# A transformer-layer kernel: the recurrent branch's merge gate computed during the recurrence, its output projection among the attention units

## What was changed

Gate groups 0 to 7 move from behind every third attention unit to between each "mod" and "modT" of the recurrence stage. Their tanh goes straight to `merged`, which now lies on the memory of `x`. "ornn" 0 to 5 move into the attention, behind units 10, 12, 14, 18, 20 and 22; 6 and 7 stay behind it. The chunks of the ring are ordered and placed for that, with an explicit slot for fourteen of them, and the splits are put beside other groups. As `x` is overwritten, it is fetched a second time (1.5 MB), into `x2`, on the queue of the weights ahead of the first chunk of `w_out`; the second norm's output and the experts' buffers change places accordingly.

```diff
+ORNN_AT = (10, 12, 14, 18, 20, 22)
...
     plan = [("mod", c) for c in range(4)]
     plan += [("xrnn", 0), ("xrnn", 1), ("qlat", 0), ("kvlat", 0)]
-    plan += [("mod", c) for c in range(4, 12)]
+    plan += [("gate", 0)] + [("mod", c) for c in range(4, 9)] + [("gate", 1)] + [("mod", c) for c in range(9, 12)]
     plan += [("uq", 0), ("ukv", 0), ("grnn", 0), ("grnn", 1)]
-    plan += [("gate", 0), ("gate", 1), ("ornn", 0), ("ornn", 1), ("gate", 2), ("gate", 3), ("omla", 0)]
+    plan += [("ornn", 0), ("ornn", 1), ("gate", 2), ("gate", 3), ("omla", 0)]
...
-            g += [("mod", 4 + n // 2, "act"), ("modT", 4 + n // 2, "dve")]
+            g += [("mod", 4 + n // 2, "act"), ("gate", n // 2, "act"), ("modT", 4 + n // 2, "dve")]
...
-        if i % 3 == 2 and i // 3 < 8:
-
-            g += [("gate", i // 3, "act")]
-    for c in range(2):
-        g += [("ornn", 4 * c + b, "dve") for b in range(4)]
+        if i in ORNN_AT:
+
+            g += [("ornn", ORNN_AT.index(i), "dve")]
+    g += [("ornn", b, "dve") for b in range(len(ORNN_AT), 8)]
...
-    plan = spread("y", [("score", i) for i in (0, 2, 4, 6)]) + spread(("ornn", 0), [("score", i) for i in (9, 12, 15, 18)])
-    plan += spread("hT", [("ornn", b) for b in range(4)]) + spread(("ornn", 1), [("ornn", b) for b in range(4)])
-    plan += spread("yatt", [("ornn", b) for b in range(4, 8)]) + spread(("gate", 2), [("ornn", b) for b in range(4, 8)])
+    plan = spread("y", [("score", i) for i in (0, 1, 2, 3)]) + spread(("ornn", 0), [("score", i) for i in (4, 5, 6, 7)])
+    plan += spread(("ornn", 1), [("score", i) for i in (10, 12, 13, 14)])
+    plan += spread(("gate", 2), [("ornn", b) for b in (4, 4, 5, 5)])
+    plan += spread("hT", [("ornn", b) for b in (6, 6, 7, 7)]) + spread("yatt", [("gate", 8), ("gate", 8), ("gate", 9), ("gate", 9)])
...
+CHUNK_SLOTS = {("gate", 0): 0, ("mod", 4): 1, ("mod", 5): 2, ("mod", 6): 3, ("mod", 7): 1, ("mod", 8): 2, ("gate", 1): 3,
+               ("mod", 9): 1, ("mod", 10): 2, ("mod", 11): 0, ("uq", 0): 1, ("ukv", 0): 2, ("grnn", 0): 0, ("grnn", 1): 3}
...
-        merged = view(at_kl, KT, NTOK)
+        merged = view(at_x, KT, NTOK)
+        x2 = view(at_hT, NT, D)
+        h2T = view(at_x, KT, NTOK)
...
+                if (kind, c) == ("wout", 0):
+                    sp.wait_ge(filled, done("gate", 15))
+                    sp.dma_start(x2[:, 0, :], io["x_prompt"][0]).then_inc(x_in, 16)
+                    sp.dma_start(x2[:, 1:3, :], io["x_sample"][0].rearrange("(t p) n -> p t n", p=P)).then_inc(x_in, 16)
...
                 elif kind == "gate":
                     if which == 0:
-                        act.wait_ge(filled, done("lru", (15, 1)))
-                        act.wait_ge(lru_done, 8)
-                    if which >= 8:
-                        act.wait_ge(*out_of("ornn", which - 8))
-                    act.activation(gbuf[:, which % 8, :], b[:, 0:NTOK], ACT.Tanh, scale=0.5).then_inc(freed["act"], 1)
+                        act.wait_ge(xs_ready, NT)
+                    act.activation((merged if which < 8 else gbuf)[:, which % 8, :], b[:, 0:NTOK], ACT.Tanh, scale=0.5).then_inc(freed["act"], 1)
...
                 elif kind == "ornn":
-                    if which == 0:
-                        dve.wait_ge(filled, done("score", len(UNITS) - 1))
                     dve.wait_ge(*out_of("gate", which))
-                    stt(merged[:, which, :], gbuf[:, which, :], 1.0, b[:, 0:NTOK], ALU.add, ALU.mult).then_inc(freed["dve"], 1)
+                    stt(merged[:, which, :], merged[:, which, :], 1.0, b[:, 0:NTOK], ALU.add, ALU.mult).then_inc(freed["dve"], 1)
```

More of the change, by code:

```diff
@@ L352, in hybrid_step @@
         twice = rounded("twice", after(NT * 2 * T, moe_end), NT, 2 * T)
-        at[0] = at_hT
-        hid = view(after(HID, at_xc), HID)[T:2 * T]
-        heT = view(after(HB * T, at_xc), HB, T)
+        at[0] = at_x
+        hid = view(after(HID, at_hT), HID)[T:2 * T]
+        heT = view(after(HB * T, at_hT), HB, T)
         S = []
         for u in range(2):
-            full = nc.alloc_sbuf_tensor_at(f"S{u}", [P, NT * QUAD * T], F32R, offset=BASE + 4 * after(NT * QUAD * T, at_xc))
+            full = nc.alloc_sbuf_tensor_at(f"S{u}", [P, NT * QUAD * T], F32R, offset=BASE + 4 * after(NT * QUAD * T, at_hT))
             S.append(full[:, :].rearrange("p (t u s) -> p t u s", t=NT, u=QUAD))
[L360 to L364, removed]
+        SWT = [rounded("SWT1", after(NTOK + 2, at_hT), NTOK + 2)]
+        pos_more = view(after(MORE * NT, at_hT), MORE, NT)
+        comb_more = rounded("comb_more", after(MORE * NT * 2, at_hT), MORE, NT * 2)
+        wcur = rounded("wcur", after(NT * 2, at_hT), NT, 2)
+        chosen = view(after(MORE * NE, at_hT), MORE, NE)
         at[0] = extra_at + 2 * SLOT
@@ L378, in slot_of @@
         def slot_of(key):
-            return SPLIT_SLOTS[key][0] if key in SPLIT_SLOTS else chunk_no[key] % RING
+            if key in SPLIT_SLOTS:
+                return SPLIT_SLOTS[key][0]
+            return CHUNK_SLOTS[key] if key in CHUNK_SLOTS else chunk_no[key] % RING
         def chunk_ap(key):
@@ L760, in _ @@
                     for f in range(4):
-                        act.activation(hT[:, f, t * P:t * P + P], b[:, f * P:f * P + P], ACT.Identity, scale=scale2[:, f, min(t, 1):min(t, 1) + 1],
+                        act.activation(h2T[:, f, t * P:t * P + P], b[:, f * P:f * P + P], ACT.Identity, scale=scale2[:, f, min(t, 1):min(t, 1) + 1],
                                        bias=mcol[:, SH2 + f, min(t, 1):min(t, 1) + 1]).then_inc(h2T_low if f < 3 else freed["act"], 1)
@@ L777, in _ @@
                     act.wait_ge(filled, done("ornn", 7))
-                    act.activation(xs[:, t, :], x[:, t, :], ACT.Square, accum_out=ss[:, 9 + t:10 + t]).then_inc(sumsq, 1)
+                    act.activation(xs[:, t, :], x2[:, t, :], ACT.Square, accum_out=ss[:, 9 + t:10 + t]).then_inc(sumsq, 1)
                     act.wait_ge(sumsq, NT + t + 1)
@@ L824, in _ @@
                 dst = y_prompt[0] if t == 0 else y_sample[0, (t - 1) * P:t * P]
-                act.dma_start(dst, x[:, t, :]).then_inc(stored, 16)
+                act.dma_start(dst, x2[:, t, :]).then_inc(stored, 16)
             act.wait_ge(stored, 16 * 6)
@@ L848, in stt, with norm_x @@
                 return dve.scalar_tensor_tensor(out=out, in0=a, scalar=s, in1=b, op0=op0, op1=op1)
-            def norm_x(col, n_root, tiles):
+            def norm_x(col, n_root, tiles, x):
                 dve.wait_ge(root, n_root)
@@ L988, in _ @@
                 if kind == "mix" and which in ((1, 1), (2, 0)):
-                    norm_x(9, 8 + which[0] - 1, [which[0] - 1])
+                    norm_x(9, 8 + which[0] - 1, [which[0] - 1], x2)
                 if who == "dve":
@@ L1006, in _ @@
                         dve.wait_ge(x_in, 32)
-                        norm_x(0, 1, range(NT))
+                        norm_x(0, 1, range(NT), x)
                         dve.tensor_copy(ones_r, ones).then_inc(exact_ready, 1)
@@ L1113, in _ @@
                         dve.wait_ge(*out_of("gb1", (1, 1)))
+                        dve.wait_ge(x_in, 64)
                     seg = slice(512 * hf, 512 * hf + 512)
@@ L1119, in _ @@
                     dve.wait_ge(freed["dve"], emptied_by[n][1])
-                    tt(x[:, t, seg], x[:, t, seg], scratch[place % 2], ALU.add).then_inc(x_ready, 1)
+                    tt(x2[:, t, seg], x2[:, t, seg], scratch[place % 2], ALU.add).then_inc(x_ready, 1)
                     if which in ((0, 0), (1, 1)):
@@ L1126, in _ @@
                     if which == (2, 1):
-                        norm_x(9, 8 + t, [t])
+                        norm_x(9, 8 + t, [t], x2)
                 elif kind == "h2T":
@@ L1132, in _ @@
                             f = 4 + f4
-                            ts(hT[:, f, t * P:t * P + P], b[:, f4 * P:f4 * P + P], scale2[:, f, min(t, 1):min(t, 1) + 1], ALU.mult,
+                            ts(h2T[:, f, t * P:t * P + P], b[:, f4 * P:f4 * P + P], scale2[:, f, min(t, 1):min(t, 1) + 1], ALU.mult,
                                mcol[:, SH2 + f, min(t, 1):min(t, 1) + 1], ALU.add).then_inc(h2T_high if f4 < 3 else freed["dve"], 1)
@@ L1268, in _ @@
                 chain(tt(acc[:, t, :], acc[:, t, :], bc[:, min(t, 1), :], ALU.mult))
-                tt(x[:, t, :], x[:, t, :], acc[:, t, :], ALU.add).then_inc(final, 1)
+                tt(x2[:, t, :], x2[:, t, :], acc[:, t, :], ALU.add).then_inc(final, 1)
         @block.tensor
@@ L1425, in _ @@
                         for f in range(KT):
-                            mm = pe.matmul(b[0:NR, 0:P], router_w[:, f, :], hT[:, f, t * P:t * P + P], start=(f == 0), stop=(f == KT - 1))
+                            mm = pe.matmul(b[0:NR, 0:P], router_w[:, f, :], h2T[:, f, t * P:t * P + P], start=(f == 0), stop=(f == KT - 1))
                     else:
                         for f4 in range(4):
```

(2 more changed lines are left out.)

## The computation

```python
def token_mixer(h, rnn_h0, ctx_ckv, ctx_krope, rope, lw):
    proj = h @ lw['w_in']
    x_rnn, g_rnn, q_lat, kv_lat, k_rope, gate_logits = jnp.split(proj, list(SPLITS), axis=-1)
    y_rnn, h_final = rglru_branch(x_rnn, g_rnn, rnn_h0, lw)
    ...
    y_att = block_attention(q, k, v)
    gates = jax.nn.sigmoid(gate_logits).reshape(bsz, t_len, N_BRANCHES, D_MODEL)
    merged = gates[:, :, 0] * (y_rnn @ lw['w_o_rnn']) + gates[:, :, 1] * (y_att @ lw['w_o_mla'])
    return merged @ lw['w_out'], h_final, ckv, k_rope

def latent_layer(x, cond, rnn_h0, ctx_ckv, ctx_krope, rope, lw):
    sh1, sc1, g1, sh2, sc2, g2 = modulation(cond, lw['w_mod'], lw['b_mod'])
    h = rms_norm(x, lw['norm1_g']) * (1.0 + sc1) + sh1
    mix = token_mixer(h, rnn_h0, ctx_ckv, ctx_krope, rope, lw)[0]
    x = x + g1 * mix
    h = rms_norm(x, lw['norm2_g']) * (1.0 + sc2) + sh2
    return x + g2 * hier_moe(h, lw)
```

## Where the time went without the edit

| what | value |
|---|---|
| time, median of 3 | 830.91 us (827.94 to 831.25) |
| the profiled execution's own time | 824.59 us |
| its span | 822.7 us |
| TensorE busy | 714.1 us, 87% |
| VectorE busy | 397.5 us, 48% |
| ScalarE busy | 256.8 us, 31% |
| GpSimd busy | 105.2 us, 13% |
| first "lru" matmul | 120.51 us |
| first "qlT" transpose, right behind the last "modT" | 199.56 us |
| first score matmul | 285.21 us |
| first "ornn" matmul | 370.70 us |

### Its profile

How to read it: one execution, slowest core, us unless ns; L and a number is a source line. 1 busy time by engine, 2 the same in 40 slices (tenths; PEclk the granted TensorE clock), 3 DMA queues, 4 the chain that set the end, 5 groups by cost and what they waited for, 6 DMA issues and landing times.

```text
span 822.7 us, 8980 instructions
## 1 busy us (share of the span) xinstructions
PE 714.1 (87%) x3292; PEld 428.0 (52%) x3292; DVE 397.5 (48%) x814; ACT 256.8 (31%) x477; POOL 105.2 (13%) x67
## 2 busy tenths in 40 slices
PE   2579995676999799999999897699999999998993
PEld 0145562334555456669999675544444544433561
DVE  0344314888657464434404964446553543533326
ACT  0301127786455423333234234122222221221100
POOL 7000000000000480005556711000000000000000
PEclk9999997888999999999999999799999999999776
DMA  9973237635020500200422506699999999999601
GB/s 262 373 287 103 102 128 276 217 108 205 0 103 3 202 1 4 100 0 28 178 103 103 205 0 250 263 385 392 396 395 392 393 397 392 393 395 395 231 40 76
DMA packets 76312, 170.24 MB, mean 207 GB/s; under 512 B 2952, under 2 KB 5616, under 8 KB 76272
## 3 DMA queue, kind: packets, MB, share of 16 engines
q1 hardware_dynamic: 74080, 165.95, 54.7%
q0 software_dynamic: 688, 1.57, 0.9%
q10 hardware_dynamic: 1504, 2.18, 0.8%
HBM read 167.96 MB, written 1.73 MB: 206 GB/s over the span
## 4 chain that ended last, share of the span: by engine, by line
PE 42%; DVE 4%; DMA 4%; POOL 2%; SPq 2%; ACT 1%; issue 1%; DVEq 0%; ACTq 0%
PE bank L1488 12%; PE bank L1525 7%; PE bank L1290 3%; PE bank L1292 3%; PE bank L1291 3%; PE bank L1457 3%; DVE mem L840 3%; POOL ring_r L581 2%; PE bank L1475 2%; DMA mem<-in_exp_w 2%; PE bank L1466 2%; SPq L505 2%; PE bank L1344 1%; DMA mem<-in_w_o_mla 1%; DMA mem<-in_w_out 1%
## 5 line engine op out<-in xcount | busy, mean ns | idle before, releaser
L1344 PE MATMUL bank<-mem 128*128 128x384 f32 x384 | 130.8, 498 | 5.8 <-DVE mem L845 4.8
L840 DVE TENSOR_TENSOR mem<-mem,bank 128x512 f32<-128x512 f32 (+1 forms) x119 | 74.4, 683 | 106.2 <-ACT mem L793 91.7
L1488 PE MATMUL bank<-mem 128*64 128x512 f32 x272 | 120.0, 593 | 3.9 <-DMA mem<-in_exp_w 3.1
L840 DVE TENSOR_TENSOR mem<-mem 128x386 f32<-128x386 f32 (+13 forms) x183 | 100.7, 556 | 42.6 <-ACT mem L683 15.6
L1489 PE MATMUL bank<-mem 128*64 128x512 f32 x272 | 120.0, 593 | 0.0
L1344 PEld LDWEIGHTS bank<-mem 128*128 128x128 f32 x384 | 73.1, 194 | 55.9 <-DVE mem L845 5.0
L581 POOL TENSOR_TENSOR ring_r<-mem,ring_r 128x1024 fp32r<-128x1024 f32 x28 | 71.0, 2562 | 109.0 <-ACT ring_r L649 108.6
L1488 PEld LDWEIGHTS bank<-mem 128*64 128x64 f32 x272 | 37.0, 137 | 81.9 <-issue 75.1
L1525 PE MATMUL bank<-mem 128*64 128x512 f32 x272 | 66.8, 636 | 3.3 <-ACT mem L798 3.3
L848 DVE SCALAR_TENSOR_TENSOR ye<-bank,mem,ye 64x512 fp32r<-64x512 f32 x34 | 25.5, 749 | 49.8 <-ACT ye L811 49.1
L811 ACT ACTIVATE ye<-bank,mem 64x512 fp32r<-64x512 f32 x34 | 23.2, 682 | 68.3 <-PE bank L1525 67.8
(11 more groups left out here) (220 smaller groups left out, 1157.3 us busy)
## 6 DMA issues: line engine op xcount, KB each, us to landing
mem<-in_exp_w SPq DMA_DIRECT2D x102, 1024.0 KB, 14.1
mem<-in_w_mod SPq DMA_DIRECT2D x12, 2048.0 KB, 8.1
mem<-in_w_in SPq DMA_DIRECT2D x8, 2048.0 KB, 7.8
mem<-in_w_o_rnn SPq DMA_DIRECT2D x2, 2048.0 KB, 10.9
mem<-in_w_out SPq DMA_DIRECT2D x2, 2048.0 KB, 7.7
mem<-in_w_o_mla SPq DMA_DIRECT2D x1, 2048.0 KB, 8.6
mem<-in_w_in SPq DMA_DIRECT2D x1, 1536.0 KB, 16.9
out<-mem ACTq DMA_DIRECT2D x3, 512.0 KB, 2.7
```

The lines of the kernel that those rows point to most:

```text
L840: return dve.tensor_tensor(out, a, b, op, **kw)
L1344: mm = pe.matmul(b[:, 0:NTOK], w[:, f, P * (which % 4):P * (which % 4) + P], hT[:, f, :], start=(f == 0), stop=(f == KT - 1))
L1488: pe.matmul(banks[0][0:T, :], xk[:, f, :], w1[b][:, f, :], start=(f == 0), stop=(f == KT - 1))
```

## Measured

Faster: a run takes 3.0% less time than it did.

The changed kernel takes 806.67 us (median of 4, 800.81 to 807.23) where the kernel before took 830.38 us (median of 4, 827.94 to 831.25): 0.9703 of the time, 95% interval 0.9653 to 0.9753, so 23.7 us less by the medians.

A forecast was written before the change was run, and what follows sets the result against it. TensorE was taken to bound the attention units and projections, but not the recurrence, where it idled. The terms +10 - 8.5 - 26 + 1 + 1 = -22.5 us, all on TensorE's path, gave 808 us, range 797 to 819.

The forecast's parts named there:

- TensorE idles in the recurrence, ahead of the modT transposes, and the gates fit there: Recurrence: TensorE idles 27.6 us ahead of eight modT groups waiting for ScalarE's copy of mod; eight gate groups fill that gap.
- The price of a gate group: Gates moved into the recurrence: one group is 16 matmuls at 501 ns, 5.5 us at most, 43 to 44 us in all.
- The recurrence stage grows by 10 us: Recurrence, 79 us long before: grows by 10 us and is bound by TensorE and ScalarE alike.
- what the fuller engine wins back in clock: Recurrence: a fuller TensorE regains clock, which offsets part of the gate work beyond the gap; no separate size given.
- The attention gets 8.5 us shorter: Attention units: lose 43.5 us of gates, gain 26 us of ornn, give back 9 us in ten units without filler.
- the chain of maximum, exponential and scaling: First ten attention units, without filler: this chain sets their length, 2.5 us on average against about 1.6 us of TensorE work.
- The six ornn groups gone from behind the attention save 26 us: Behind the attention: six ornn groups of 4.3 us leave for places among the units, saving 26 us there.
- A wait of ScalarE for the second gate's weights may cost 1 us: Late in the attention: ScalarE may wait for the second gate's weights, costing 1 us.
- The second fetch of x costs 1 us: Ahead of w_out: fetching x again delays the first w_out chunk by about 4 us, mostly hidden, costing 1 us.
- Mostly hidden: First w_out chunk: its delay of about 4 us hardly shows, since the second chunk's splits end last there.
- Experts unchanged: Experts stage: the change leaves its time as it was, adding nothing to the sum.
- The rival: Recurrence: tanh of gates stretches the ScalarE-VectorE chain by 43 us, only 34.5 us saved later, about 841 us; slower: chance 0.03.

## Looking back

### Why the prediction was right, and where its terms missed

The prediction was 808 us, range 797 to 819, and the kernel takes 806.7 us, against 830.4 before.

**Main cause.** Eight gate groups, 43.5 us of TensorE's work in one block, moved from the attention units, where they cost part of their length, into the recurrence, where TensorE had waited and where they made the stage only 2.9 us longer. With the gates put in one block behind the recurrence instead, and the rest of the change left in, the kernel took 842.3 us, 35.6 us more. With the recurrent output projection (ornn) put back behind the attention, it took 814.7 us: that half of the change is worth 8.0 us, and the gates' move, which is what this run keeps, the other 15.7 of the 23.7 us (13.6 against 828.3 us of the kernel before as it ran beside it).

**TensorE idles in the recurrence, ahead of the modT transposes, and the gates fit there: right.** The wait was 27.6 us and is 0.0 after. The price of a gate group was also near, 5.5 us against 5.26 measured, though not by the working given: 16 matmuls of 501 ns would be 8.0 us, as the records of matmuls overlap. The 5.5 us come from the busy time of such groups, 49.8 us for nine.

**The recurrence stage grows by 10 us: mis-sized, it grew by 2.9.** The term that failed is what the fuller engine wins back in clock. The prediction left 43.5 - 27.6 - 10 = 6 us for it. Measured: TensorE was busy 50.9 us of 79.1 before, and the same matmuls take 82.0 - 42.1 (gates, eight times 5.26 us) = 39.9 us after: 11.0 us. The idle time of 28.2 us and these 11.0 us together take up 39.2 of the gates' 42.1 us. The clock granted was 0.85 of 2.4 GHz in the mean of the stage before, a part of it at 1.2 GHz, with gaps of 4 to 5 us in five of the eight iterations; it is 1.00 after, with none. The Trainium skill, "TensorE: Matmul & The Clock Gate", section "What's actually happening", says that the engine's default state is throttled and that activity releases it. This trace agrees: with the gaps filled the clock rose from 0.85 to 1.00, and the lru matmuls took 488 ns each in place of 636. That TensorE alone would bind the stage, and not ScalarE beside it, is seen in iterations of 10.25 us without a gap.

**The attention gets 8.5 us shorter: mis-sized, it was 3.3.** The sum took a unit without filler at 2.5 us, so 25 us ahead of the first ornn group; it was 30.2 us (291.15 to 321.31). The prediction's mechanism, the chain of maximum, exponential and scaling, was right, but it took the 2.8 us from one maximum to the next in the kernel before as given and did not ask what made them so long. GpSimd was at work there. The change also moved more of GpSimd's work, the high and low parts of y and of the first ornn weights, beside the first eight units; before, it was spread up to unit 18. While GpSimd works, VectorE takes 1.70 us to scale 128x384 probabilities, and 0.42 us when it doesn't. Held back until the tenth unit, GpSimd lets units 3 to 9 pass in 16.3 us, not 22.9.

Most of these 6.6 us are paid through the clock: 5.4 us are the units' own matmuls, on which TensorE was busy for 12.65 us in place of 18.01, at a mean clock of 0.79 in place of 0.51; the waits shrank by 1.2 us. With 7.8 us of redundant matmuls in these units the clock stayed at 1.00 and they took 22.0 us, as the added matmuls used up what the clock gave back. What the clock alone is worth there, with GpSimd at work, stays open. The filler had hidden nearly all of this in the kernel before: with GpSimd busy for 9.15 us three units and their gate took 10.69 us, and 10.38 us with it idle. The Trainium skill, "SBUF — State Buffer", section "Who interferes with whom", says that a tensor_scalar in a mode that uses both of VectorE's ports contends with GpSimd, and that the one that issues first keeps the shared pair for its whole instruction. This trace agrees as far as the times go: three slow scalings began behind the start of a GpSimd subtraction of 2.3 us and ended 0.1 to 0.2 us behind its end. In which mode they ran, no run here shows.

**The six ornn groups gone from behind the attention save 26 us: right**, 25.0 us. What the prediction did not separate is that a group among the units is neither free nor at its full length: without any filler the units took 66.1 us, six ornn groups made them 82.2, and eight gates had made them 85.5. The gates' departure was thus worth about 19.4 us there, not 43.5, and ornn's move 25.0 - 16.1 = 9 us. The 19.4 us are rough, as the high and low parts are made beside other units in the two kernels.

**A wait of ScalarE for the second gate's weights may cost 1 us: about right.** ScalarE waited 2.92 us for them late in the attention, and TensorE then stood for 0.65 us.

**The second fetch of x costs 1 us: mis-sized, it was about 2.2.** "Mostly hidden" was the step that failed. The prediction looked at the second chunk of w_out, whose splits had ended last before; but ScalarE waits in program order 4.97 us for the first chunk, and with it the high parts of `merged` come late, which the first mix groups need. With the fetch issued behind that chunk it took 117.2 us from the second gate's first group to the experts, in place of 119.4, and 117.5 before the change.

**Missing terms.** The projections behind the recurrence got 2.0 us longer, since VectorE and ScalarE enter them with less of a lead: TensorE waits 2.9 us for VectorE ahead of the first grnn group and runs it in part at the lower clock (0.85 from 215 to 220 us). "Experts unchanged" holds: they took 301.0 us before and 303.8 us after in the profiled executions, but in six more, of kernels with one part changed, 301.0 to 304.2 us, by the clock that was granted there (0.94 to 0.92).

**The sum.** By the stages of the two traces the misses were -7.1 us (recurrence), +4.2 (units, with the 1 us allowed for ScalarE's wait), +1.0 (ornn behind the units), +2.0 (projections), +1.0 (from the second gate to the experts), and +3.8 in the stages ahead of the recurrence and in the experts, where executions of one kind differ as much. They nearly cancelled. By the traces the gain is 17.7 us, by the medians 23.7, and the forecast of -22.5 lay nearer to the medians. That nearness is partly luck.

**The rival**, that each tanh of a gate holds up ScalarE and the stage grows by the full 43 us, didn't come about: ScalarE waited for gate groups, 11.7 us in all, but was still done with its copy of mod before TensorE had finished the gate: at 141.31 us, for instance, with modT starting at 141.57.

### What to carry to other kernels

Where TensorE waits for another engine in every iteration, put independent matmuls of the length of the wait behind the group that is waited for; count the idle time and also what the granted clock gives back to the matmuls already there, which was 11.0 us beside 28.2 us here. Price work that leaves a stage by what the stage is without it, not by its own length: 43.5 us of gates had cost about 19.4 us there. Look also at what runs on other engines beside the stretch that loses its filler, as GpSimd's work did here: it made six units 22.9 us long in place of 16.3. When a buffer is overwritten and fetched again, put the new fetch behind the transfer that an in-order engine waits for next: 2.2 us here.

### What the runs showed of the hardware

A VectorE scaling of 128x384 in float32 took 1.70 us beside GpSimd's splits and 0.42 us without; one of 128x128 took 2.25 us and 0.29 us, so that the smaller one lost more. It looks as if each waited out the GpSimd subtraction that was already running: subtractions from 301.75, 305.15 and 308.69 us ended at 304.10, 307.49 and 311.03, and the scalings that began at 301.93, 306.01 and 309.55 ended at 304.18, 307.71 and 311.25. What counts then is when the two meet, not the size.

The clock was lower through stretches in which TensorE had been given work in short pieces with gaps: 0.50 with 8.41 of 10 us busy, where it had been busy 5.22 of the 10 us before. With GpSimd held back it came back sooner and without added work, 1.00 with 7.93 of 10 us busy, after 0.66 with 7.25 of 10 us busy. So a low clock can follow from a chain on other engines, and still cost time of its own: one unit of the same work, with GpSimd idle both times, took 3.26 us at 0.50 and 2.37 us at 1.00. Redundant matmuls raised the clock too, from 0.51 to 1.00 over six units, but took 7.8 us, nearly all of the 8.1 us that it gave back.
